# Three modulation chunks of the second layer move from the first layer's sample phase to the second layer's context phase

## The edit

Chunks 7, 8 and 9 of the second layer leave the first layer's sample turns, which now have 3, 2, 2 and 2 chunks, and are computed in the second layer's own context turn, which now has 3. The bias rows, slab loads and stores of these three are issued in the second layer's context phase by a helper that the sample phase now uses too. The second layer's context phase waits for the three stores before it reads its modulation rows back.

```diff
--- before.py
+++ after.py
@@ -300,12 +300,12 @@
 
         EARLY = 4
         ROWS = {(0, "E"): [(0, j) for j in range(4)], (0, "P"): [(0, j) for j in range(4, 10)],
-                (0, "S"): [(0, 10), (0, 11)] + [(1, j) for j in range(10)],
-                (1, "E"): [], (1, "P"): [], (1, "S"): [(1, 10), (1, 11)]}
+                (0, "S"): [(0, 10), (0, 11)] + [(1, j) for j in range(7)],
+                (1, "E"): [], (1, "P"): [(1, 7), (1, 8), (1, 9)], (1, "S"): [(1, 10), (1, 11)]}
         CHUNKS = [ROWS[l, "E"] + ROWS[l, "P"] + ROWS[l, "S"] for l in range(DEPTH)]
         FIRST_ROW = {(l, "P"): len(ROWS[l, "E"]) for l in range(DEPTH)} | {(l, "S"): len(ROWS[l, "E"]) + len(ROWS[l, "P"]) for l in range(DEPTH)}
         DN_ROWS = {(0, "P"): 3, (0, "S"): 0, (1, "P"): 0, (1, "S"): 0}
-        IN_TURN = {(0, "P"): (3,), (0, "S"): (3, 3, 3, 3), (1, "P"): (0,), (1, "S"): (1, 1, 0, 0)}
+        IN_TURN = {(0, "P"): (3,), (0, "S"): (3, 2, 2, 2), (1, "P"): (3,), (1, "S"): (1, 1, 0, 0)}
 
         def chunk_no(l, s, n, i):
 
@@ -439,6 +439,7 @@
         HM = arena[:, 29696:30720]
         MODR = {"P": view(3072, 3, D), "A": view(3072, 3, D), "B": view(24576, 3, D)}
         STATIC_ROWS = EARLY + len(ROWS[0, "P"])
+        FIRST_BIAS = (STATIC_ROWS, 0)
         EARLY_ROWS = arena[0:GROUPS, 24576:24576 + STATIC_ROWS * 512]
 
         def chunk_row(l, i):
@@ -733,6 +734,18 @@
                 layer, j = CHUNKS[l][i]
                 sp.wait_ge(row_summed, i + 1)
                 sp.dma_start(mod_dram[layer, :, j * 512:j * 512 + 512], chunk_row(l, i)).then_inc(rows_stored, 16)
+
+            def chunk_slabs(l, first, end, stored):
+
+                for i in range(first, end):
+                    load_slab(l, ("row", i))
+                    if i > first:
+                        store_row(l, i - 1)
+                        stored += 16
+                        if i + 1 < end:
+                            sp.wait_ge(rows_stored, stored)
+                            load_bias(l, i + 1)
+                return stored
 
             def load_norm(l, which, key, loaded):
 
@@ -820,11 +833,19 @@
                 else:
                     sp.dma_start(XIN["S"], x_dram[0:NS].rearrange("b p d -> p b d")).then_inc(x_loaded["S"], 16)
                     load_mods_1(l, "S")
-                load_slabs(l, ("dn", "P", 2), ("hgg", "P"))
                 if l == 0:
+                    load_slabs(l, ("dn", "P", 2), ("hgg", "P"))
                     late = FIRST_ROW[l, "S"]
                     sp.wait_ge(row_summed, late)
                     sp.dma_start(mod_dram[0, :, EARLY * 512:STATIC_ROWS * 512], EARLY_ROWS[:, EARLY * 512:STATIC_ROWS * 512]).then_inc(rows_stored, 16)
+                    stored += 16
+                else:
+                    load_bias(l, 0)
+                    load_bias(l, 1)
+                    load_slabs(l, ("dn", "P", 2), ("hi", "P"))
+                    stored = chunk_slabs(l, 0, FIRST_ROW[l, "S"], stored)
+                    load_slab(l, ("hgg", "P"))
+                    store_row(l, FIRST_ROW[l, "S"] - 1)
                     stored += 16
                 first = names.index(("merge", "P", 0, 0))
                 for name in names[first:first + 4]:
@@ -838,8 +859,7 @@
                         sp.dma_start(A[name].rearrange("a l d h k v -> (a l) d k h v")[bass.ds(l, 1), d].rearrange("a k h v -> k (a h) v"),
                                      heads(states[:, m, d, :])).then_inc(states_stored, 16)
                 sp.dma_start(rows[0:P, :], A["peer_subkeys"][bass.ds(l, 1)].rearrange("a s n k -> n (a s) k")).then_inc(params_loaded, 16)
-                if l == 0:
-                    sp.wait_ge(rows_stored, stored)
+                sp.wait_ge(rows_stored, stored)
                 load_residual_mods(l, "P")
                 for name in names[first + 4:names.index(("out", "P", 1)) + 1]:
                     load_slab(l, name)
@@ -858,14 +878,7 @@
                 load_bias(l, late)
                 load_bias(l, late + 1)
                 load_slabs(l, ("dn", "S", 0), ("hi", "S"))
-                for i in range(late, len(CHUNKS[l])):
-                    load_slab(l, ("row", i))
-                    if i > late:
-                        store_row(l, i - 1)
-                        stored += 16
-                        if i + 1 < len(CHUNKS[l]):
-                            sp.wait_ge(rows_stored, stored)
-                            load_bias(l, i + 1)
+                stored = chunk_slabs(l, late, len(CHUNKS[l]), stored)
                 load_slab(l, ("hgg", "S"))
                 store_row(l, len(CHUNKS[l]) - 1)
                 stored += 16
@@ -1934,8 +1947,7 @@
                 if l == 0 and i < STATIC_ROWS:
                     dve.wait_ge(early_bias_loaded, 16)
                 else:
-                    late = FIRST_ROW[l, "S"]
-                    dve.wait_ge(bias_loaded[i % 2], 16 * ((i - late) // 2 + 1))
+                    dve.wait_ge(bias_loaded[i % 2], 16 * ((i - FIRST_BIAS[l]) // 2 + 1))
                 dve.wait_ge(row_product, i + 1)
                 out = chunk_row(l, i)
                 stt(out, src[0:GROUPS, :], 1.0 if CHUNKS[l][i][1] // 2 in (1, 4) else 0.0, out, ALU.add, ALU.add).then_inc(row_summed, 1)
```

## The computation

```python
def _layer(x, cond, p, lb, rot, s0):
    mod = jax.nn.silu(cond) @ p['ada_w'] + p['ada_b']        # 1024 x 6144 weights a layer
    sh1, sc1, g1, sh2, sc2, g2 = jnp.split(mod[:, None, :], 6, axis=-1)
    h = x * (1.0 + sc1) + sh1
    mix, finals = _token_mix(h, p, lb, rot, s0)              # gated delta, retention, HGRN2, merge
    x = _layernorm(ALPHA * x + g1 * mix, p['ln_g'][0], p['ln_b'][0])
    h = x * (1.0 + sc2) + sh2
    ffn = _peer(h, p['peer_wq'], p['peer_subkeys'], p['peer_u'], p['peer_v'])
    x = _layernorm(ALPHA * x + g2 * ffn, p['ln_g'][1], p['ln_b'][1])
    return x, finals
```

## The kernel as it stood

| | us |
|---|---|
| Median of 3 runs (lowest, highest) | 6193.28 (6181.94, 6193.59) |
| Profiled execution, its own time | 6187.41 |
| Span of its trace | 6185.5 |
| TensorE busy / DVE busy / GpSimd busy | 4929.5 (80%) / 3998.2 (65%) / 3079.8 (50%) |
| First layer, sample phase: starts of the four HGRN turns | 1186.95, 1241.55, 1295.94, 1350.80 |
| Output gate's products after the fourth | 1401.97 |
| Second layer, sample phase: starts of the four HGRN turns | 4256.47, 4292.40, 4328.90, 4364.90 |

### One profiled run, no edit

How to read it: one execution, slowest core, us unless ns; L and a number is a source line. 1 busy time by engine, 2 the same in 40 slices (tenths; PEclk the granted TensorE clock), 3 DMA queues, 4 the chain that set the end, 5 groups by cost and what they waited for, 6 DMA issues and landing times. The chain is left out here.

```text
span 6185.5 us, 56957 instructions
## 1 busy us (share of the span) xinstructions
PE 4929.5 (80%) x19119; PEld 2980.7 (48%) x19119; DVE 3998.2 (65%) x8499; ACT 1511.2 (24%) x3038; POOL 3079.8 (50%) x2860
## 2 busy tenths in 40 slices
PE   5888898988778687777768789989777877867776
PEld 3665864447545243332247658645655533323322
DVE  3236767666777676677633378678777767666763
ACT  4324321421111121112144252215201112111211
POOL 0010134336577677777720101343575767777775
PEclk8999999999889899999979889999888989999998
DMA  4453056539899999999963621554598999999997
GB/s 166 148 212 129 15 167 218 194 116 379 299 388 395 383 379 405 402 416 408 401 232 108 219 72 32 182 208 151 220 368 322 404 378 376 387 373 412 403 413 317
DMA packets 559871, 1731.08 MB, mean 280 GB/s; under 512 B 49114, under 2 KB 61552, under 8 KB 559400
## 3 DMA queue, kind: packets, MB, share of 16 engines
q0 software_dynamic: 368640, 1342.34, 55.9%
q1 hardware_dynamic: 190942, 385.09, 17.2%
HBM read 1713.52 MB, written 16.35 MB: 280 GB/s over the span
## 5 line engine op out<-in xcount | busy, mean ns | idle before, releaser
L2158 DVE CUSTOM_DVE_ANT_0 arena<-arena 128x1024 f32<-128x1024 f32 x794 | 971.3, 1226 | 506.4 <-DMA arena<-in_peer_u,peer_idxs 504.6
L1414 PE MATMUL ps<-arena 128*128 128x512 f32 x2152 | 1060.8, 636 | 297.2 <-DMA arena<-in_peer_v,peer_idxs 157.7
L2706 POOL DMA_INDIRECT arena<-in_peer_u,peer_idxs x794 | 866.2, 1091 | 563.3 <-DVE arena L2158 296.6
L2706 POOL DMA_INDIRECT arena<-in_peer_v,peer_idxs x710 | 784.5, 1105 | 411.7 <-issue 168.6
L1414 PEld LDWEIGHTS ps<-arena 128*128 128x128 f32 x2152 | 418.8, 203 | 909.8 <-issue 754.3
L958 PE MATMUL ps<-hT,slab 128*128 128x512 f32 (+1 forms) x2048 | 594.3, 453 | 22.4 <-DVE arena L2460 12.5
L1812 ACT ACTIVATE arena<-consts,arena 128x128 f32<-128x128 f32 x960 | 330.1, 393 | 871.8 <-PE ps L1414 499.0
L2158 DVE CUSTOM_DVE_ANT_0 states<-states,arena 128x1024 f32<-128x1024 f32 x294 | 359.8, 1224 | 234.4 <-DMA states<-in_peer_u,peer_idxs 233.0
L1325 PE MATMUL ps<-hT,slab 128*128 128x256 f32 (+1 forms) x2304 | 456.1, 352 | 44.2 <-ACT arena L1761 24.0
L1414 PE MATMUL ps<-slab,arena 128*128 128x512 f32 x776 | 381.1, 633 | 109.4 <-ACT arena L1812 61.6
L958 PEld LDWEIGHTS ps<-hT,slab 128*128 128x128 f32 x2048 | 332.1, 204 | 277.1 <-issue 259.9
(11 more groups left out here) (313 smaller groups left out, 8158.1 us busy)
## 6 DMA issues: line engine op xcount, KB each, us to landing
slab<-in_w_in SPq DMA_DIRECT2D x88, 2048.0 KB, 9.2
slab<-in_ada_w SPq DMA_DIRECT2D x23, 2048.0 KB, 8.1
arena<-in_w_branch SPq DMA_DIRECT2D x36, 1024.0 KB, 19.8
slab<-in_w_out SPq DMA_DIRECT2D x12, 2048.0 KB, 17.1
slab<-in_peer_wq SPq DMA_DIRECT2D x12, 2048.0 KB, 18.8
arena<-mod_scratch SPq DMA_DIRECT2D x30, 512.0 KB, 12.5
arena<-in_peer_u,peer_idxs POOLq DMA_INDIRECT x794, 6.5
arena<-in_peer_v,peer_idxs POOLq DMA_INDIRECT x710, 7.3
```

The lines of the kernel that those rows point to most:

```text
L1414: last = mm(ps[ACC_BANKS[e][half]][:, :], diag[(added(e, j) - 1) % DIAGS], row(e, 1, j)[:, 512 * half:512 * half + 512], start=(j == PE_RO ...
L2158: v.tensor_tensor_reduce(out=row(e, 0, j), in0=row(e, 0, j), in1=h_block(e), scale=1.0, scalar=0.0, op0=ALU.mult, op1=ALU.add, accum_out=p ...
L2706: g_.indirect_dma_start(out=row(e, table, j), out_offset=None, in_=(u_rows, v_rows)[table], in_offset=bass.IndirectOffsetOnAxis(ap=PKU["id ...
```

## Timing with the edit

The kernel now needs 0.56% less time.

The kernel after takes 6160.11 us (median of 4 runs, 6145.15 to 6163.36), against 6193.43 us before (4 runs). The ratio is 0.9944 with a 95% interval of 0.9923 to 0.9965, so it is 22 to 48 us faster, 35 us by the ratio. In a second set of runs on one chip (10 of after, 31 of before) the ratio was 0.9964, interval 0.9944 to 0.9984, which is 22 us, from 10 to 35. The forecast was 6179 us, with 6191 to 6169 as its range.

The account below looks back on a forecast made before the run. The HGRN stage was priced from its own turns, TensorE computing level products with DVE just ahead or behind. 6193.3 - 33.8 saved + 20.7 added = 6180.2 us, other terms 0 to 1 us; stated as 6179 us, range 6169 to 6191.

Parts of the forecast that it names:

- The price of the third chunk: First layer's last three sample turns: slab wait plus products go, 11.9, about 12.4 and 12.5 us, together 36.8 us.
- The allowance of 1 us a turn for DVE: First layer's last three sample turns: waits for DVE's next level fill part of the hole, cutting 36.8 to 33.8 us saved.
- The cost of the addition: Second layer's context turn: three chunks add 20.7 us, from 57.9 us in the first layer's turn against 37.2 us.
- 33.8 had been forecast: First layer's sample turns: net saving of 33.8 us, the 36.8 us removed less 1 us a turn for DVE waits.
- The way to the other side: Sample turns: DVE waits for gathered expert rows, some 4 us a turn saved, context turn costs 20.7; kernel 6202 us.

## Looking back

### Why the prediction fell short of the gain

A turn is the HGRN stage of one sample block (or of the context block), in which TensorE computes seven levels of products that DVE prepares. A chunk is one of the 12 pieces of a modulation vector, computed in a gap of a turn.

**The main cause of the gain is what the prediction named: the third chunk of three sample turns was wholly exposed.** With two chunks in place of three, the first layer's last three sample turns take 124.6 us (mean of three traces, 120.8 to 127.7) in place of 161.6 (mean of three, 160.4 to 163.7): 37.0 us less, 12.3 a turn. With the three chunks left out and computed nowhere the kernel was 37 us faster (ratio 0.9940, interval 0.9916 to 0.9964). The three chunks in the second layer's context turn cost 17.6 to 18.2 us there, and added alone made the kernel 12 us slower (interval from 2 faster to 27 slower). The kernel as a whole became 35 us faster in one set of runs (22 to 48) and 22 us in another (10 to 35); 6179 us, 14 under the time before, was forecast, and 6160 was measured.

**The price of the third chunk was right as read, 36.8 us.** It was summed from 3.3 to 4.2 us of waiting for the weight slab and 8.3 to 8.6 us of products a turn. With only the wait removed the three turns were 16.1 us shorter: the 11.5 us of waits, and 4.2 us because the chunk then ran at the full clock, 7.03 us. Three chunks at that length are 21.1 us, and 16.1 + 21.1 = 37.2, which agrees with the 37.0 measured, though the 16.1 stands on a single trace. With one product of eight left and the wait kept, the turns were only 10.6 us shorter in one trace: in each, the level products behind the stop met the low clock in the chunk's place (5.4 to 5.9 us for 3.84).

**The allowance of 1 us a turn for DVE was a wrong step.** The prediction said that part of the hole would be filled by waits for DVE's next level, because turns without chunks show such waits, and took 3 us off. But those turns have neither chunk in which DVE can catch up. After two chunks DVE has its part of the last level ready 5.92 us after TensorE begins the four last levels, and TensorE needs it after about 5.8 us, so it does not stop: its level products waited 9.9 us for DVE in the three turns before and 9.9 us after.

**The cost of the addition was mis-sized by 3.1 us.** The prediction took 20.7 us, from a context turn of 57.9 us in the first layer. That trace had caught a low clock there (chunks of 8.25 and 8.44 us where full clock gives 7.03). A second trace of the same kernel has 54.8 us for the same turn, and the second layer's turn came out at 54.8 us in both traces of the kernel after, 17.6 more than 37.2. The slab wait in it, 3.2 us, was in the turn that the prediction read.

**The clock was not compared before rows of one place were used as a price at another.** In the context turn this cost the 3 us just told. In the last three sample turns it cost little, since the low clock on the third chunk was in the rows that were read. But it varies from trace to trace: the four turns were granted 0.94, 0.94 and 0.91 of full clock in the three traces with three chunks a turn, 0.99 and 0.93 in the two traces of the kernel after and 0.93 with the chunks only left out. In the mean the four turns became 38.5 us shorter (216.8 to 178.3) where 33.8 had been forecast, and 1.5 of it come from the first turn, which has three chunks in every kernel. The Trainium skill, page "TensorE: Matmul & The Clock Gate", section "HAM oscillation — how this bites in real kernels", names waits for a transfer between groups of products as what throttles the array again. The chunk that stopped for its slab in these turns (8.3 to 8.6 us) against the one that did not (7.03) agrees, but the stop alone does not decide. After slab waits of 3.20 to 3.60 us the third chunk still ran in 7.03 us in eight turns of these traces, each time behind a second chunk of 7.03 us; and the second chunk, with no wait for a slab right before it, was slow in several turns (8.04 and 8.24 us in the kernel before, 7.74 to 8.18 in one trace of the kernel after).

**The range was too narrow for how much stretches vary that no edit touches.** With the terms as measured the sum is -38.5 + 17.8 = -20.7 us, or 6172 to 6173 us, which is inside the forecast range; the measured time is outside. The remaining 1 to 14 us of the two measurements (22 and 35) have no cause that a run shows. The traces show a place that is large enough: a stretch of gathered expert rows late in the second layer took 264.9 and 265.4 us in the two traces of the kernel before, but 255.4 and 249.1 in those of the kernel after, the same 102 MB at 386 and 387 against 400 and 409 GB/s. It also took 250 to 252 us with the chunks left out, with one product of eight and without the slab wait, and 261.4 us with the chunks only added. Whether the shorter turns bring it about, and how, stays open. Another stretch varies without such an order: the one from the first layer's sample turns to the second layer's context turn, the same instructions in all, took from 2000.8 us (second trace of after) to 2027.0 (no slab wait), with 2008.4 and 2018.6 in the two traces of before. Two traces of before differ by 25.9 us in span (6185.5 and 6211.4). So neither the 23.9 us between the spans of the first two traces nor the last 10 us of the measured gain can be argued from single traces.

**The way to the other side did not happen.** It was that the gathered expert rows would pace the shorter turns and leave only 4 us of each. They left 12.3.

### What to carry to other kernels

Work put in a gap is free only until the other engine has caught up: the first chunk of a turn cost little (in the second layer 36.1 to 37.2 us with one chunk, 33.7 to 36.0 with none), the third cost all of its products and its wait. To price what a removed piece leaves behind, look at the other engine at that very place, and compare when its next piece is ready with when this engine would ask for it (here 1275.36 and 1277.25 us against 1275.07 and about 1277), not at turns with another amount of filling. A load that can start only when the piece before has freed the buffer costs its wait and, on TensorE, may cost some clock after it. And before a duration from one place is used as the price at another, compare its granted clock with that of the same products elsewhere (7.03 against 8.25 and 8.44 us).

### What the runs showed of the hardware

A low clock after a stop is not saved by shortening the products right behind it. In the kernel before, the chunk behind a slab wait was granted 0.50 of full clock (1.2 of 2.4 GHz) for its first 3 us. With this third chunk cut to one of its eight products, the level products behind it (x32) took 5.4 to 5.9 us instead of 3.84; with the slab wait removed, the chunk took 7.03 us instead of 8.3 to 8.6. A stop of this length does not always bring the low clock: in eight turns the chunk ran in 7.03 us right after a wait of 3.20 to 3.60 us. The clock also differs between executions of one kernel: the same unedited context turn took from 54.5 to 58.5 us in eight traces, and the four sample turns of the kernel after 173.1 and 180.5 us. The Trainium skill, page "TensorE: Matmul & The Clock Gate", section "What's actually happening", says that at the start of a kernel the number of slow products varies from run to run; these traces agree in so far as the same holds in the middle of a kernel.

With all DMA engines busy, the same 102 MB of gathered rows came at 386 to 409 GB/s in eight traces, so that the stretch took from 249 to 265 us.
